# The last projection of a two-block network as one level of Strassen's method, its weight sums made in DRAM

**Trace summary.** One profiled execution on the slowest core, in us unless ns is written; L12 is line 12 of the kernel. 1 busy time (PEld: TensorE's weight loads), 2 busy tenths in 40 slices (PEclk: granted clock), 3 DMA queues, 4 the chain that ended last, 5 costly groups with the idle time before them and its releaser, 6 DMA issues.

```text
span 1301.0 us, 19815 instructions
## 1 busy us (share of the span) xinstructions
PE 1267.0 (97%) x8174; PEld 1009.2 (78%) x8174; DVE 640.2 (49%) x994; ACT 543.4 (42%) x838; POOL 539.1 (41%) x432
## 2 busy tenths in 40 slices
PE   6999999999999999999998899999999999999998
PEld 5788888866778887677787677788788888888887
DVE  4350004885421366786367656274655657561000
ACT  5541344786655233453544544453422223222120
POOL 6544344222134444444231225412454555554443
PEclk9999999999999999999999999999999999999999
DMA  9835222212212223321210123201222222222223
GB/s 387 342 130 207 98 86 77 82 33 98 65 52 94 97 97 126 132 98 65 97 67 5 50 72 140 98 33 65 97 88 82 91 97 97 97 77 89 89 91 107
DMA packets 20549, 133.26 MB, mean 102 GB/s; under 512 B 2280, under 2 KB 2408, under 8 KB 7408
## 3 DMA queue, kind: packets, MB, share of 16 engines
q1 hardware_dynamic: 18720, 119.50, 26.0%
q10 hardware_dynamic: 1744, 12.53, 2.5%
HBM read 125.71 MB, written 6.31 MB: 101 GB/s over the span
## 4 chain that ended last, share of the span: by engine, by line
PE 91%; DVE 4%; ACT 3%; issue 1%; DMA 0%; POOL 0%; SPq 0%; DVEq 0%; ACTq 0%
PE banks L433 89%; PE banks L440 2%; DVE arena L1891 1%; DVE arena L1888 1%; DVE arena L1893 1%; DMA arena<-in_mem 0%; ACT weights_high L1124 0%; ACT arena L1161 0%; ACT memory_high L1171 0%; ACT arena L1334 0%; ACT arena L1335 0%; ACT arena L1333 0%; DVE arena L1849 0%; DVE arena L1844 0%; DVE arena L2112 0%
## 5 line engine op out<-in xcount | busy, mean ns | idle before, releaser
L2345 POOL TENSOR_TENSOR weights_low<-weights,weights_high 128x512 fp32r<-128x512 f32 (+2 forms) x388 | 499.4, 1319 | 656.0 <-ACT weights_high L1124 656.0
L433 PE MATMUL banks<-h_high_low,weights_high 128*128 128x512 f32 x880 | 358.2, 407 | 1.6 <-ACT arena L1361 1.6
L433 PE MATMUL banks<-h_low,weights_high 128*128 128x512 f32 x880 | 348.8, 396 | 0.0
L433 PE MATMUL banks<-h_high_low,weights_low 128*128 128x512 f32 x880 | 348.7, 396 | 0.0
L1124 ACT ACTIVATE weights_high<-weights 128x2048 fp32r<-128x2048 f32 (+3 forms) x106 | 178.5, 1684 | 340.2 <-PE banks L433 340.2
L433 PEld LDWEIGHTS banks<-h_high_low,weights_high 128*128 128x128 f32 x880 | 165.9, 188 | 45.9 <-issue 5.7
L433 PEld LDWEIGHTS banks<-h_low,weights_high 128*128 128x128 f32 x880 | 166.0, 189 | 41.8 <-issue 3.6
L433 PEld LDWEIGHTS banks<-h_high_low,weights_low 128*128 128x128 f32 x880 | 165.8, 188 | 40.4
L433 PE MATMUL banks<-arena 64*64 64x64 f32 (+6 forms) x1800 | 117.7, 263 | 4.0 <-issue 2.6
L433 PEld LDWEIGHTS banks<-arena 64*64 64x64 f32 (+3 forms) x1800 | 85.7, 147 | 29.8 <-issue 23.2
L1971 DVE TENSOR_TENSOR xres<-banks,xres 128x512 f32<-128x512 f32 x24 | 16.6, 690 | 141.0 <-PE banks L433 141.0
(11 more groups left out here) (332 smaller groups left out, 2018.1 us busy)
## 6 DMA issues: line engine op xcount, KB each, us to landing
weights<-in_stream SPq DMA_DIRECT2D x82, 1024.0 KB, 4.9
weights<-in_down SPq DMA_DIRECT2D x16, 704.0 KB, 4.1
arena<-in_ada SPq DMA_DIRECT2D x8, 1024.0 KB, 12.6
arena<-in_ada SPq DMA_DIRECT2D x8, 512.0 KB, 7.5
h<-in_stream SPq DMA_DIRECT2D x2, 1024.0 KB, 9.7
xres<-in_x SPq DMA_DIRECT2D x1, 2048.0 KB, 28.3
x_kept<-xres ACTq DMA_DIRECT2D x1, 2048.0 KB, 6.3
xres<-x_kept ACTq DMA_DIRECT2D x1, 2048.0 KB, 7.7
```

The source lines that it names most:

```text
L433: ins = nc.tensor.matmul(o, lhsT, rhs, start=start, stop=stop, skip_group_check=skip)
L2345: nc.gpsimd.tensor_tensor(lo_of(c)[:, cols], raw_of(c)[:, cols], hi_of(c)[:, cols].bitcast(F32), ALU.subtract).then_inc(sem("weights_split ...
```

**Old kernel.**

| | before |
|---|---|
| times of three executions | 1298.53, 1301.38, 1302.22 us |
| span of the profiled execution | 1301.0 us |
| TensorE matmul busy | 1267.0 us (97%) |
| VectorE, ScalarE, GpSimd busy | 640.2 us (49%), 543.4 us (42%), 539.1 us (41%) |
| chain that ended last | TensorE 91%, VectorE 4%, ScalarE 3% |
| moved by DMA | 133.26 MB, on average 102 GB/s |

**Reference program.**

```python
def conv_ffn(xn, w_up, conv_w, conv_b, w_down):
    h = xn @ w_up                       # 512 x 1024 by 1024 x 5632
    a, b = jnp.split(h, 2, axis=-1)
    ...                                 # c: a causal convolution of three taps over the tokens of a
    return (jax.nn.gelu(c, approximate=False) * b) @ w_down   # 512 x 2816 by 2816 x 1024
...
    h = h + conv_ffn(...)
    return h
```

**Change tried.** The `down` product is cut into two halves along each of its three sides, and its four quarters are put together from seven half-size products, the forms, instead of eight (`FORMS = 7`). Each form has four output tiles of 128 features by 256 tokens, each summed over 11 inner tiles with three matmuls, so there are 28 weight chunks of 1408 columns and 924 matmuls of 256 columns. Four of the forms need sums of activation quarters, which VectorE makes (in front of or among the splits), and four need sums of weight quarters. These sums are made in a DRAM buffer, `sums_kept`: ScalarE's queue issues copies of a quarter, and GpSimd issues 16 accumulating DMAs of 704 KB, in the first block, with waits of GpSimd for the copies and of ScalarE for the additions. Forms are processed in a fixed order; some go on accumulating in the PSUM bank of an earlier one (`DOWN_ONTO`), and VectorE moves a bank to the residual after each form. In `down` the low parts of the weights are made by VectorE, save those of the first form and of the first chunk of each other form, which GpSimd makes; five raw and low slots and four high slots are used there, two of each lying in the buffers of the normalized input that `up` has finished with.

```diff
 DOWN_K = KF // 2
-DOWN = 2 * KD
+DOWN_N = T // 2
+DOWN_PAIRS = KD // 2
+DOWN_W = DOWN_K * P
+A11, A12, A21, A22 = range(4)
+S1, S2, S3, S4 = range(4)
+FORMS = 7
+DOWN = FORMS * DOWN_PAIRS
+DOWN_RAW, DOWN_HI = 5, 4
+GROUPS = ((0, 3), (3, 6), (6, 9), (9, 11))
 
...
 
-        gact_raw, gact_lo, gact_hi = at(0, KF, T), at_r("gact_low", 0, KF, T), \
-            at_r("gact_high", KF * T, KF, T)
+        gact_raw, gact_lo = at(0, KF, T), at_r("gact_low", 0, KF, T)
+        quad = KF * T // 4
+        t_raw = [at(KF * T + quad * i, DOWN_K, DOWN_N) for i in range(2)]
+        t_lo = [at_r(f"t{i}_low", KF * T + quad * i, DOWN_K, DOWN_N) for i in range(2)]
+        t_hi = [at_r(f"t{i}_high", KF * T + quad * (2 + i), DOWN_K, DOWN_N) for i in range(2)]
+
+        def quarter(v, half, side):
+            return v[:, DOWN_K * half:DOWN_K * (half + 1), DOWN_N * side:DOWN_N * (side + 1)]
+
+        q11, q12, q21, q22 = (quarter(gact_raw, i, n) for i in range(2) for n in range(2))
+        form_raw = [q11, t_raw[0], q22, t_raw[1], q12, q11, q21]
+        form_lo = [quarter(gact_lo, 0, 0), t_lo[0], quarter(gact_lo, 1, 1), t_lo[1], quarter(gact_lo, 0, 1),
...
+        DOWN_HI_SLOT = [(STREAM + i) % HI for i in range(HI)] + [2, 3]
+        FROM_POOL = tuple(i for i in range(DOWN) if i < DOWN_PAIRS or i % DOWN_PAIRS == 0)
+
+        def down_slot(i):
+            return DOWN_SLOT[i % DOWN_RAW]
...
+
+        DOWN_BANKS = (4, 0, 0, 4, 0, 0, 4)
+        DOWN_BEFORE = {2: 1, 3: 0, 4: 2, 5: 4, 6: 3}
+        DOWN_ONTO = (2, 3, 5)
+
+        def down_bank(i):
+            f, p = down_form(i)
+            return bank[DOWN_BANKS[f] + p][:, 0:DOWN_N]
 
...
                             norm_sum(5, T)
                     free_slot.append(slot)
                     chunk_end[-1] = ("up", 2 * j + 1, half)
-            for m in range(KD):
-                o = M.take(pe, ("down", m))
-                for part in range(2):
-                    slot, w = next_chunk(DOWN_K, P)
-                    for k in range(DOWN_K):
-                        kf = DOWN_K * part + k
-                        split_ready(k, DOWN_K)
-                        if m == 0:
-                            pe.wait_ge(sem("gact_split"), kf + 1)
-                        mm3(o, [p_[:, k, :] for p_ in w], (gact_hi[:, kf, :], gact_lo[:, kf, :]),
-                            kf == 0, kf == KF - 1, M.filled if kf == KF - 1 else None)
-                    free_slot.append(slot)
-            assert len(chunk_end) == STREAM + DOWN
+            M.use([4, 5, 6, 7, 0, 1, 2, 3])
+            for i in range(DOWN):
+                f, p = down_form(i)
+                if f in DOWN_BEFORE:
+                    pe.wait_ge(sem("down_moved"), DOWN_PAIRS * DOWN_BEFORE[f] + p + 1)
+                else:
+                    M.take(pe, ("down", f, p))
+                o = down_bank(i)
+                whi, wlo = (v(i).rearrange("p (k n) -> p k n", k=DOWN_K) for v in (down_hi, down_lo))
+                for k in range(DOWN_K):
+                    g = k // 3
+                    if i not in FROM_POOL and k == 0:
+                        pe.wait_ge(sem("down_low"), i + 1 - sum(j < i for j in FROM_POOL))
+                    elif i in FROM_POOL and k % 3 == 0:
+                        pe.wait_ge(sem("down_low_pool"), len(GROUPS) * FROM_POOL.index(i) + g + 1)
+                    if p == 0 and f < 2:
+                        pe.wait_ge(sem("forms_split"), DOWN_K * f + k + 1)
+                    elif p == 0 and k % 3 == 0:
+                        pe.wait_ge(sem("forms_split"), 2 * DOWN_K + len(GROUPS) * (f - 2) + g + 1)
+                    last = k == DOWN_K - 1
+                    right = t_hi[f % 2][:, k, :], form_lo[f][:, k, :]
+                    mm(o, whi[:, k, :], right[0], k == 0 and f not in DOWN_ONTO, False, skip=True)
+                    mm(o, whi[:, k, :], right[1], False, False, skip=True)
+                    mm(o, wlo[:, k, :], right[0], False, last, sem("down_done") if last else None, skip=True)
+            assert len(chunk_end) == STREAM
...
+            def down_high(i):
+
+                act.wait_ge(*down_loaded(i))
+                if i < DOWN_HI:
+                    full(("up", KF - 1, int(i > 0)))
+                else:
+                    act.wait_ge(sem("down_done"), i - DOWN_HI + 1)
+                nc.scalar.activation(down_hi(i), down_raw(i), ACT.Copy).then_inc(sem("down_hi"), 1)
...
             act.dma_start(kx_kept, kx0).then_inc(sem("keys_kept"), 16)
+            for to in (S1, S3):
+                act.dma_start(sums_kept[to], down_in[A21]).then_inc(sem("sums_copied"), 16)
             rows_out("va", va)
             o = TR.full(act, "gate")
...
+            act.wait_ge(sem("sums_added"), 2 * 16 * DOWN_PAIRS)
+            act.dma_start(sums_kept[S2], sums_kept[S1]).then_inc(sem("sums_copied"), 16)
 
             N = PAIRS * NB
...
+            act.wait_ge(sem("sums_added"), 3 * 16 * DOWN_PAIRS)
+            act.dma_start(sums_kept[S4], sums_kept[S2]).then_inc(sem("sums_copied"), 16)
             for m in range(SIDE_G, 16):
...
                     for m in (2 * j - 2, 2 * j - 1):
-                        M.wait_out(act, ("up", m, 1))
-                        high(gact_hi[:, m, :], gact_raw[:, m, :], sem("gact_hi"))
+                        if m < DOWN_K:
+                            M.wait_out(act, ("up", m, 1))
+                        else:
+                            act.wait_ge(sem("forms_made"), m - DOWN_K + 1)
+                        f, k = divmod(m, DOWN_K)
+                        high(t_hi[f][:, k, :], form_raw[f][:, k, :], sem("forms_hi"))
                 if j < KF // 2:
                     for mi in range(2):
                         m = 2 * j + mi
                         act.wait_ge(sem("conv"), m + 1)
                         nc.scalar.activation(gact_raw[:, m, :], gact_raw[:, m, :], ACT.Gelu).then_inc(sem("gelu"), 1)
-            for _ in range(DOWN):
-                split_weights()
-            assert chunks[0] == STREAM + DOWN + HI
+            assert chunks[0] == STREAM + HI
+            for i in range(HI, DOWN):
+                down_high(i)
+                f, p = down_form(i + 1)
+                if p == 0 and 2 <= f < FORMS:
+                    act.wait_ge(sem("down_done"), DOWN_PAIRS * (f - 1))
+                    for g, (first, last) in enumerate(GROUPS):
+                        act.wait_ge(sem("forms_made"), 3 * DOWN_K + (g + 1 if f == 5 else 0))
+                        high(t_hi[f % 2][:, first:last, :], form_raw[f][:, first:last, :], sem("forms_hi"))
 
 
...
                         stt(c, a[:, 2:T + 2], par("conv_w", 2 * KF + m), c, ALU.mult, ALU.add).then_inc(sem("conv"), 1)
                 if j:
                     for m in (2 * j - 2, 2 * j - 1):
-                        dve.wait_ge(sem("gact_hi"), m + 1)
-                        low(gact_lo[:, m, :], gact_raw[:, m, :], gact_hi[:, m, :], sem("gact_split"))
+                        M.wait_out(dve, ("up", m, 1))
+                        f, k = divmod(m, DOWN_K)
+                        if f == 0:
+                            tt(t_raw[0][:, k, :], q11[:, k, :], q12[:, k, :], ALU.subtract).then_inc(sem("forms_made"), 1)
+                        else:
+                            dve.wait_ge(sem("forms_made"), k + 1)
+                            tt(q12[:, k, :], q12[:, k, :], q22[:, k, :], ALU.subtract).then_inc(sem("forms_made"), 1)
+                            stt(t_raw[1][:, k, :], q22[:, k, :], -1.0, t_raw[0][:, k, :], ALU.mult, ALU.subtract)\
+                                .then_inc(sem("forms_made"), 1)
+                        dve.wait_ge(sem("forms_hi"), m + 1)
+                        low(form_lo[f][:, k, :], form_raw[f][:, k, :], t_hi[f][:, k, :], sem("forms_split"))
...
+                return tt(v, v, o, op)
+
+            def down_out(i):
+
+                f, p = down_form(i)
+                dve.wait_ge(sem("down_done"), i + 1)
+                if f:
+                    dve.wait_ge(sem("down_moved"), i - DOWN_PAIRS + 1)
+                else:
+                    M.wait_out(dve, ("xo", KD - 1))
+                o = down_bank(i)
+                c11, c12 = tile_of(p, 0, 0, DOWN_N), tile_of(p, 0, DOWN_N, T)
+                c21, c22 = tile_of(p, 1, 0, DOWN_N), tile_of(p, 1, DOWN_N, T)
+                if f == 3:
+                    to_output(c12, o, ALU.add)
+                    both = tile_of(p, 1).rearrange("q (a n) -> q a n", a=2)
+                    ins = to_output(both, o.unsqueeze(1).broadcast_to([P, 2, DOWN_N]), ALU.subtract)
+                else:
+                    c, op = {0: (c11, ALU.add), 1: (c22, ALU.subtract), 2: (c12, ALU.add), 4: (c22, ALU.add),
+                             5: (c21, ALU.add), 6: (c11, ALU.add)}[f]
+                    ins = to_output(c, o, op)
+                ins.then_inc(sem("down_moved"), 1)
+
+            def down_low(i):
+
+                if i < DOWN and i not in FROM_POOL:
+                    dve.wait_ge(sem("down_hi"), i + 1)
```

(113 more changed lines are left out.)

**Estimate beforehand.** The prediction took TensorE to bound the kernel where the change acts. It set 13 to 17 us saved in columns against 2 us of waiting and 1 us for copies and additions, and stated 1288 us, range 1283 to 1300.

**Effect.** Run time went down by 0.93%.

The changed kernel took 1288.93 us, the median of four executions (1288.32 to 1291.47), beside 1300.99 us for the kernel before (now of four executions): a ratio of 0.9907, with a 95% interval of 0.9891 to 0.9923. It is faster by 12.1 us, inside the range and next to the forecast of 1288 us.

A forecast was written before the change was run, and what follows sets the result against it.

The forecast's parts named there:

- Savings in columns: Down projection: 924 matmuls of 256 columns cost 105 to 109 us against about 122, saving TensorE 13 to 17 us.
- The weight load doesn't add: Down projection: the weight load, now hidden under a matmul of half the length, adds nothing to TensorE's time.
- Waits in the first form: Start of the down projection: GpSimd makes all low parts of the first form; 2 us of waiting allowed.
- VectorE keeps up: Down projection: VectorE's low part of 1.9 us, about 1 us splitting and 0.4 us output stay below 3.8 us.
- Copies and additions in DRAM: First block: most of their time hides beside partly idle GpSimd and DMA engines; 1 us allowed.
- The way to a slower kernel: First block: GpSimd and ScalarE waits for copies and additions delay weight splitting, ending at about 1310 us; chance of slower 0.08.

**Why the prediction was right.**

**The main cause.** The kernel is faster because TensorE, which paces the down projection before and after, does seven half-size products in place of eight: 924 matmuls of 256 columns at 118.4 ns, 109.3 us, instead of 528 of 512 columns at 233 ns, 123 us. Adding an eighth form of the same kind gave 1305.43 us, 15.5 us more in the stage and a ratio of 1.0028 to the kernel before. All of the gain, and a little more, is the product left out; the rearrangement alone is a small loss.

**Savings in columns, forecast 13 to 17 us.** Right, at the lower end: 13.7 us. The prediction took the spacing of 256-column matmuls from the memory projection of the same kernel, 114 to 118 ns, and the stage ran at 118.4. It took the old spacing from a count, 173 matmuls in 40 us or 231 ns; from the first start to the last it was 233, so the old stage was 1 us longer than the 122 us of the prediction.

**The weight load doesn't add.** The prediction let the load of the stationary operand hide under a matmul of half the length. Right at this width, but with less room than it saw. Half of the old 233 ns would be 116.7 ns, so 924 matmuls pay 1.6 us over it. In a run in which each matmul took only 128 columns the spacing was still 111.7 ns where the clock was full: the changed kernel runs 6% above that floor, as its weight loads, busy for 40.00 of 40 us, hint.

**Waits in the first form, forecast 2 us.** The prediction allowed them because GpSimd makes all the low parts of the weights (what is left of a weight beside its rounded high part) of the first form, the first of the seven products. Right in the engine and nearly in size: 2.7 us, by two idle places of TensorE at the fifth chunk, the first of the second form. But the 2 us were an allowance without a sum behind them, and neither the late start nor the slower subtractions that the trace shows were in it. GpSimd made the low parts of five chunks in a row; it could start on the second only when ScalarE had its high part at 1176.2 us, after the last matmul of the up projection, and was done with the fifth at 1196.4. A chunk took it 3.6 to 3.8 us alone, as long as TensorE's 33 matmuls, but 5.05 and 7.17 us where VectorE subtracted too. With the fifth chunk's low part made by VectorE the kernel took 1289.18 us: the wait moved to the fourth chunk, which now took GpSimd 7.76 us. The Trainium skill's page SBUF — State Buffer, section Who interferes with whom, says that a VectorE instruction with two SBUF inputs contends with a GpSimd instruction that reads SBUF; the trace agrees, with 0.95 us against 1.75 for the same VectorE subtraction of 768 columns.

**VectorE keeps up.** Right: a low part of 1408 columns took 1.63 us alone and 2.08 beside GpSimd (forecast: 1.9 alone), and VectorE was busy 30.54 of 40 us, without a wait of TensorE for it.

**Copies and additions in DRAM, forecast 1 us.** They cost less than could be measured. Without them the kernel took 1288.92 us (ratio 0.9898 against 0.9907, intervals that overlap), and two weight chunks on either side of them lie 382.18 us apart with them, 382.17 without them and 382.19 in the kernel before. The DMA engines went from 43% to 96% busy in the first block's stretch from 120 to 150 us, and TensorE stayed busy all of it (30.00 of 30 us). The way to a slower kernel, that their waits would hold up the weight splitting, did not come about.

**The sum.** Forecast -15 in the middle for columns, +2 and +1 for waits; in the traces -13.7 for columns, +2.7 for waits, +0.2 ahead of the stage and -0.5 behind it: -11.3 between the two spans, and -12.1 us between the medians. The terms of the prediction, taken from 1301.38 us, give 1289.4 us; the stated 1288 is 1.4 us lower, and the prediction says nothing of why. That the measured 1288.93 us lies within 1 us of either is partly luck, as two errors cancel: the columns gave 1.3 us less than the middle of their forecast, and the sums in DRAM didn't cost the 1 us allowed.

**What to carry to other kernels.**

Where TensorE has no idle time, one level of Strassen's method pays an eighth of the product's matmul time, less what the shorter matmuls add: take their spacing from matmuls of the same width in the same trace, not from halving, and expect no such gain from a further halving to 128 columns, where the spacing here stayed at 111.7 ns. Weight sums can be made long ahead in DRAM while TensorE sets the pace: here they took the DMA engines from 43% to 96% busy in a stretch of 30 us and cost nothing that could be measured. Don't divide work between two engines by the time that each takes alone: a chunk of subtractions on GpSimd took about twice as long beside VectorE's (7.17 and 7.76 us against 3.64), so that handing over a part only moved the wait.

**What the hardware showed that was not expected.**

- A matmul of 128 columns with a fresh 128 by 128 stationary operand started 111.7 ns after the one before it at the full granted clock, one of 256 columns 118 ns. At half the clock the 128-column ones were 213 ns apart, so this floor goes with TensorE's clock. Whether it is the load itself or another cost of each pair of load and matmul was not separated.
- With 128 columns the granted clock fell to 0.50 in mid-stage, after waits of 0.53 and 1.10 us among the short matmuls, and didn't return although the engine was then recorded as busy throughout (20.00 of 20 us from 1220 us on). With 256 columns and waits of 1.50 and 0.89 us at the same place it stayed at 1.00. From 1196.92 us on 774 of its 924 matmuls were still to come. They were 213 ns apart instead of the 118.4 of the changed kernel; 95 ns more for each are 73 us, as much as this stage was longer (185.3 us against 111.98). This was one execution.
- The granted clock also fell for short stretches ahead of the stage, not at the same places in each execution. Its mean from 540 to 560 us and from 735 to 755 us was 0.91 and 0.91 in the kernel before and in the kernel after, 1.00 and 0.91 with an eighth form, and 0.91 and 0.83 with 128 columns. With the same work ahead of it the stage began at 1174.53, 1171.80 and 1176.57 us in the last three. So the two spans compared above had the same two drops, and elsewhere a shift of 2 us in the start of a stage says little about the work ahead of it.
